# Routing by token tile beside the last dense block, and only the last two expert pairs summed by products

**Profiler page.** The page is one execution under the profiler, slowest core; times in us unless marked ns, Lnnn a source line. Parts: engine busy times, 40 slices in busy tenths (PEclk is TensorE's granted clock), DMA queues, the critical chain, the costliest instruction groups (busy, mean ns, idle before and its releaser), DMA issues.

```text
span 519.5 us, 6524 instructions
## 1 busy us (share of the span) xinstructions
PE 451.1 (87%) x2246; PEld 284.2 (55%) x2246; DVE 237.9 (46%) x617; ACT 143.7 (28%) x244; POOL 81.8 (16%) x82
## 2 busy tenths in 40 slices
PE   4899999999999699992789999999999998787821
PEld 3688888888888588892333334433433433233320
DVE  3736838347845744127243245336434622011196
ACT  3464336344262532654001110111111010111014
POOL 1403535002500300011111020110110011100000
PEclk9899999999999899995579999999999999899975
DMA  8523398622122139954779999999999999997624
GB/s 312 176 67 98 101 375 266 204 89 62 62 81 81 40 112 399 380 219 187 285 303 375 413 422 417 417 419 419 419 417 420 421 419 420 417 419 291 237 95 162
DMA packets 33402, 141.80 MB, mean 273 GB/s; under 512 B 5809, under 2 KB 6081, under 8 KB 21088
## 3 DMA queue, kind: packets, MB, share of 16 engines
q1 hardware_dynamic: 28224, 132.13, 64.5%
q0 software_dynamic: 4720, 9.14, 5.1%
q10 hardware_dynamic: 432, 0.19, 0.1%
HBM read 134.04 MB, written 14.68 MB: 286 GB/s over the span
## 4 chain that ended last, share of the span: by engine, by line
PE 74%; SPq 8%; DVE 8%; DMA 7%; issue 2%; ACT 1%; DVEq 0%; POOLq 0%; ACTq 0%
PE ps_bank L1713 17%; PE ps_bank L1662 11%; PE ps_bank L1664 11%; PE ps_bank L1663 11%; PE ps_bank L1741 8%; DMA sb_wgu<-in_w_expert_up 5%; SPq L637 3%; PE ps_bank L1724 3%; PE ps_bank L1546 3%; PE ps_bank L1706 3%; SPq L644 2%; SPq L634 2%; PE ps_bank L1557 2%; PE ps_bank L1628 2%; DVE sb_x L1456 1%
## 5 line engine op out<-in xcount | busy, mean ns | idle before, releaser
L1713 PE MATMUL ps_bank<-sb_wgu,sb_xsT 128*64 128x512 f32 x512 | 123.4, 622 | 10.0 <-DMA sb_wgu<-in_w_expert_up 9.1
L1713 PEld LDWEIGHTS ps_bank<-sb_wgu,sb_xsT 128*64 128x64 f32 x512 | 38.7, 142 | 77.2 <-issue 76.9
L1662 PE MATMUL ps_bank<-sb_w_hi,sb_hT_hi 128*128 128x512 f32 x176 | 71.7, 407 | 2.2 <-DVE sb_w_lo L1072 2.2
L1664 PE MATMUL ps_bank<-sb_w_hi,sb_hT_lo 128*128 128x512 f32 x176 | 69.7, 396 | 0.0
L1663 PE MATMUL ps_bank<-sb_w_lo,sb_hT_hi 128*128 128x512 f32 x176 | 69.6, 396 | 0.0
L1741 PE MATMUL ps_bank<-sb_wd,sb_actT 128*64 128x512 f32 x256 | 60.3, 613 | 9.0 <-DVE sb_actT L1417 5.1
L1072 DVE SCALAR_TENSOR_TENSOR sb_w_lo<-sb_w_raw,sb_gmix,sb_w_hi 128x512 fp32r<-128x512 f32 x44 | 38.2, 887 | 50.8 <-ACT sb_w_hi L770 50.7
L1411 DVE TENSOR_TENSOR sb_acts<-sb_silu_g,ps_bank 128x256 f32<-128x256 f32 x16 | 6.7, 421 | 117.4 <-ACT sb_silu_g L883 117.4
L770 ACT ACTIVATE sb_w_hi<-sb_w_raw,sb_gmix 128x512 fp32r<-128x512 f32 x44 | 31.4, 721 | 64.4 <-PE ps_bank L1664 38.5
L883 ACT ACTIVATE sb_silu_g<-ps_bank 128x256 f32<-128x256 f32 x16 | 6.2, 385 | 143.0 <-PE ps_bank L1713 143.0
L1007 POOL DMA_INDIRECT sb_xs<-hx_rows,sb_row_of x16 | 16.3, 1018 | 160.3 <-DVE sb_row_of L1347 141.8
(11 more groups left out here) (194 smaller groups left out, 584.8 us busy)
## 6 DMA issues: line engine op xcount, KB each, us to landing
sb_wgu<-in_w_expert_gate_up SPq DMA_DIRECT2D x32, 1024.0 KB, 16.1
sb_wgu<-in_w_expert_up SPq DMA_DIRECT2D x32, 1024.0 KB, 18.9
sb_wd<-in_w_expert_down SPq DMA_DIRECT2D x32, 1024.0 KB, 21.3
sb_w_raw<-in_w_in SPq DMA_DIRECT2D x44, 256.0 KB, 3.1
y_rows<-sb_wide SPq DMA_DIRECT2D x16, 256.0 KB, 4.1
sb_w_raw<-in_w_out SPq DMA_DIRECT2D x16, 256.0 KB, 2.7
sb_y_in<-y_rows SPq DMA_DIRECT2D x8, 512.0 KB, 7.2
sb_x<-in_x SPq DMA_DIRECT2D x4, 512.0 KB, 6.0
```

Of the source, the lines that this page charges most:

```text
L1662: pe.matmul(dst, high[:, k, tokens(t)], w_hi_of(g), start=first, stop=False)
L1664: ins = pe.matmul(dst, low[:, k, tokens(t)], w_hi_of(g), start=False, stop=last)
L1713: ins = pe.matmul(gate_up_bank[half, :], xsT[:, k, half], wgu[slot][:, :, k, :], start=(k == 0), stop=(k == ND - 1))
```

**Timings so far.**

| what | before |
|---|---|
| median of three runs | 518.68 us |
| the profiled execution's own time | 521.34 us |
| its span in the trace | 519.5 us |
| mean granted TensorE clock | 0.938 |
| TensorE (PE) busy | 451.1 us, 87% |
| VectorE (DVE) busy | 237.9 us, 46% |
| ScalarE (ACT) busy | 143.7 us, 28% |
| read from and written to memory | 134.04 MB, 14.68 MB |
| L1724, products of the token sums | 470 ns each |
| L1443, addition of one bank to x | x32, 685 ns each |

**Computes.**

```python
def reference(x, ...):                      # x: 1 x 512 tokens x 1024, float32
    h = rmsnorm(x, norm_mix_gain); proj = h @ w_in            # 1024 x 3072
    q, k, v, gate, u, vs = split(proj)
    ret = retention(q, k, v, gate, positions, ret_gn_gain)    # 4 heads, chunks of 128
    sgu = spatial_gating(gelu(u), gelu(vs), sgu_w, sgu_b, sgu_norm_gain)
    x = x + concatenate([ret, sgu]) @ w_out                   # 1024 x 1024
    x = x + hierarchical_moe(rmsnorm(x, norm_ffn_gain), ...)
    return rmsnorm(x, final_norm_gain)

def hierarchical_moe(t, ...):               # 4 groups of 8 experts, 2 experts a token
    group_logits = t @ w_rg + b_rg; gsel = one_hot(argmax(group_logits))
    exp_logits = t @ w_re + b_re            # those of the selected group are kept
    top_v, top_i = top_k(sel_logits, 2); gates = group_prob * softmax(top_v)
    for each of 32 experts:                 # gate, up: 1024 x 256, down: 256 x 1024
        y += (silu(t @ gate[e]) * (t @ up[e]) * gates[:, e]) @ down[e]
```

**Patch.** Steps 56 to 63, the last dense block, now run token tile by token tile; their high and low parts have places of their own (`late_hi`, `late_lo` in weight slot 3, beside rows `hx` of tiles 0 and 1). Transposes, logits, scale, routing and row stores of a tile come beside the block's products for the next tiles. Experts 1 and 2 load after the last piece of `w_out`, expert 3 around the end of the block, expert 4 after the first gather. Only pairs 14 and 15 are summed by products, from four banks, ordered by token tile; fourteen pairs are sent. Six of pair 14's sums are placed among the last four steps of pair 15's gate-up products, whose weights come in halves, and two before its transposes. Rows read back of tiles 0 and 1 are added beside pair 15's down products, the rest between the last sums, and a tile's final norm may start before the last tile's sum. The output's store comes ahead of the branch for crowded experts, which is not taken here.

```diff
-SUMMED = NGROUP - 1
+SUMMED = 2
...
+LATE = NSTEP - ND
+END = LATE + NT * ND
...
+        late = ring + 3 * slot_size
+        late_hi = place("late_hi", [P, RAW, R], F32R, late)
+        late_lo = place("late_lo", [P, RAW, R], F32R, late + 8 * KiB)
+        hx = [place(f"hx{t}", [P, D], F32, offset)
+              for t, offset in enumerate((late + 16 * KiB, late + 20 * KiB, arena + 4 * KiB,
+                                          arena + 8 * KiB))]
...
-        beside += [(58 + t, ("xT", t, 0)) for t in range(NT)]
-        beside += [(NSTEP - 1, ("logits", t, 0)) for t in range(2)]
-        beside += [(NSTEP, ("xT", t, 1)) for t in range(2)]
-        beside += [(NSTEP, ("logits", 0, 1)), (NSTEP, ("xT", 2, 1)), (NSTEP, ("logits", 1, 1)),
-                   (NSTEP, ("xT", 3, 1))]
-        beside += [(NSTEP, ("logits", t, half)) for t in (2, 3) for half in range(2)]
-        beside += [(NSTEP, ("ranks",))]
+        beside += [(LATE + 4 + 2 * t, ("xT", t, 0)) for t in range(NT)]
+        beside += [(LATE + 9, ("logits", 0, 0)), (LATE + 11, ("xT", 0, 1)),
+                   (LATE + 13, ("logits", 1, 0)), (LATE + 15, ("logits", 0, 1)),
+                   (LATE + 18, ("xT", 1, 1)), (LATE + 20, ("logits", 2, 0)),
+                   (LATE + 22, ("logits", 1, 1)), (LATE + 26, ("xT", 2, 1)),
+                   (LATE + 28, ("logits", 3, 0)), (LATE + 29, ("logits", 2, 1)),
+                   (END, ("xT", 3, 1)), (END, ("logits", 3, 1)), (END, ("ranks",))]
...
+            return isinstance(r, int) and GP * r + q >= SENT
...
-            down(2, 2, s_wd[1])
-            gate_up(3, 3, s_wgu[1])
+            aux.wait_read(sp, ("mT", NT - 2, 0))
+            aux.wait_read(sp, ("mT", NT - 1, 0))
+            for slot in (1, 2):
+                gate_up(slot, slot, s_wgu[slot // 2])
+                down(slot, slot, s_wd[slot // 2])
+            def store_hx(t):
+                sp.wait_ge(s_hx, t + 1)
+                sp.dma_start(hx_rows[tokens(t), :], hx[t][:]).then_inc(s_hxout, 16)
+            for t in range(NT - 1):
+                store_hx(t)
+            main.wait_full(sp, (NB - 1, NT - 1))
+            gate(3, 3, s_wgu[1])
+            store_hx(NT - 1)
+            up(3, 3, s_wgu[1])
+            sp.wait_ge(s_hxout, 16 * NT)
             down(3, 3, s_wd[1])
-            main.wait_full(sp, (NB - 1, NT - 1))
+            sp.wait_ge(s_xs[0], 16)
             gate_up(4, 4, s_wgu[2])
             down(4, 4, s_wd[2])
-            for t in range(NT):
-                sp.wait_ge(s_hx, t + 1)
-                sp.dma_start(hx_rows[tokens(t), :], hx[:, t, :]).then_inc(s_hxout, 16)
-            sp.wait_ge(s_xs[0], 16)
             main.wait_full(sp, ("logits", NT - 1))
...
-            group(NGROUP - 1, LAST - GP)
+            sp.wait_ge(s_gu, NPAIR - GP)
+            for half in range(2):
+                for i in range(2):
+                    for m, w in ((0, w_gate), (1, w_up)):
+                        sp.dma_start(wgu[i][:, m, half_rows(half)], w[NE - 2 + i][:, half_rows(half)]
+                                     ).then_inc(s_wlast[half], 16)
+            sp.wait_ge(s_down, 2 * (NPAIR - GP))
+            for i in range(2):
+                down(i, NE - 2 + i, s_wd[0])
...
+                if t == 2:
+                    act.wait_ge(s_wlo, NSTEP)
+                if t == NT - 1:
+                    main.wait_full(act, (NB - 1, NT - 1))
+                act.wait_ge(s_rstd, t + 1)
+                act.activation(hx[t][:], x[:, t, :], ACT.Copy, scale=stat[:, 5, t:t + 1]
                                ).then_inc(s_hx, 1)
...
+            def route(t):
...
+                residual(1, t)
+                if 0 < t < NT - 1:
+                    route(t - 1)
+                if t == NT - 1:
+                    route(NT - 2)
+                rstd(1, slice(t, t + 1), 1 + t + 1).then_inc(s_rstd, 1)
+            route(NT - 1)
...
-            def gate_pair(r, q):
-                after(dve, s_sum, r, SUMS, sums_before(r, q))
+            def gate_pair(n):
+                if n:
+                    dve.wait_ge(s_sum, SUMS * n)
                 spreading(P, s_spread)
+                if n:
+                    add_back(0)
+                    add_back(1)
                 for c in range(2):
-                    after(dve, s_yhi, r, 2, sums_before(r, q), c + 1)
+                    dve.wait_ge(s_yhi, 2 * n + c + 1)
                     gated_low(c, P, s_ylo)
-            def add(i, sem, banks=sum_bank):
+            def add(i, sem, banks=sum_bank, by_tile=False):
                 c, t = divmod(i, NT)
+                if by_tile:
+                    t, c = divmod(i, 2)
                 to = x[:, t, c * R:(c + 1) * R]
                 dve.tensor_tensor(to, banks[i % len(banks)][:, :], to, ALU.add).then_inc(sem, 1)
-            def add_pair(r, q, first=0, last=SUMS, banks=sum_bank):
+            def add_pair(first, last):
                 for i in range(first, last):
-                    after(dve, s_sum, r, SUMS, sums_before(r, q), i + 1)
-                    add(i, s_added, banks)
-            def add_back(pick):
-                for t in range(NT):
-                    dve.wait_ge(s_yin[t], 16 * TOPK)
+                    dve.wait_ge(s_sum, i + 1)
+                    add(i, s_added, last_sum_bank, True)
+            def add_back(t):
+                dve.wait_ge(s_yin[t], 16 * TOPK)
+                dve.wait_ge(s_added, 2 * t + 2)
+                for pick in range(TOPK):
                     if pick:
-                        dve.wait_ge(s_back, NT * (pick - 1) + t + 1)
+                        dve.wait_ge(s_back, TOPK * t + pick)
                     dve.tensor_tensor(x[:, t, :], y_in[:, pick, t, :], x[:, t, :], ALU.add
                                       ).then_inc(s_back, 1)
+            def add_last(t):
+                dve.wait_ge(s_back, TOPK * t + TOPK)
+                for c in range(2):
+                    dve.wait_ge(s_sum, SUMS * (SUMMED - 1) + 2 * t + c + 1)
+                    add(2 * t + c, s_added, last_sum_bank, True)
+            def finished(t):
+                rstd(2, slice(t, t + 1), 1 + NT + t + 1).then_inc(s_rstd2, 1)
+                dve.wait_ge(s_rstd2, t + 1)
+                dve.scalar_tensor_tensor(outrow[:, t, :], x[:, t, :], rstd_of(2, t), gain_row[:],
+                                         ALU.mult, ALU.mult).then_inc(s_out, 1)
...
-            dve.wait_ge(s_added, SUMS * (SUMMED - 1))
-            add_back(0)
-            add_back(1)
-            dve.wait_ge(s_back, TOPK * NT)
-            add_pair(NGROUP - 1, LAST - 1, banks=last_sum_bank)
+            dve.wait_ge(s_gain, 16)
+            add_last(0)
+            add_last(1)
+            add_back(2)
+            add_last(2)
+            finished(0)
+            add_back(3)
+            add_last(3)
+            for t in range(1, NT):
+                finished(t)
...
+            for turn in range(LATE, END + 1):
+                if turn < END:
+                    t, k = divmod(turn - LATE, ND)
+                    step(LATE + k, (t,))
+                while todo and todo[0][0] == turn:
                     do(todo.pop(0)[1])
...
+            def pair_sum(n, i):
+                pe.wait_ge(s_spread, n + 1)
+                pe.wait_ge(s_ylo, 2 * n + 1 + i % 2)
+                free = max(i - len(last_sum_bank) + 1, 0)
+                if SUMS * n + free:
+                    pe.wait_ge(s_added, SUMS * n + free)
+                token_sums(i, P, s_sum, last_sum_bank, True)
...
+                last = isinstance(r, int) and GP * r + q == NPAIR - 1
+                if last:
+                    pe.wait_ge(s_wlast[0], 64)
+                else:
+                    at_least(pe, s_wgu[q % GP], r, 64, 64 * (q // GP + 1))
                 def between(k):
+                    if last and k == 3:
+                        pe.wait_ge(s_wlast[1], 64)
+                    if last and k >= 4:
+                        pair_sum(0, 2 * (k - 4))
+                        pair_sum(0, 2 * (k - 4) + 1)
...
                     if k == 1 and comes(r, q + 3) and (not isinstance(r, int) or r + q):
                         pair_rows(r, q + 3)
-                    if 3 <= k < 3 + EARLY_SUMS // 2 and before_by_sums(r, q):
-                        for i in (2 * (k - 3), 2 * (k - 3) + 1):
-                            pair_sum(r, q - 1, i)
                 gate_up((2 * q % RING, 2 * q % RING + 1), between).then_inc(s_gu, 1)
                 if isinstance(r, int) and r + q == 0:
@@ -1789,16 +1854,13 @@
                 if before_by_sums(r, q):
                     for i in range(EARLY_SUMS, SUMS):
-                        pair_sum(r, q - 1, i)
-                elif comes(r, q + 1):
+                        pair_sum(0, i)
+                if comes(r, q + 1):
                     pair_half(r, q + 1, 0)
                     pair_half(r, q + 1, 1)
                 at_least(pe, s_act, r, GP, q + 1)
                 transposed_acts(s_at)
```

(127 more changed lines are left out.)

79 lines of the change are left out of this document (21 added, 58 removed).

**Forecast.** Expert-weight transfers bound the kernel from first gather to last weight, then a mostly VectorE chain. Terms: +1 (stream) - 4.7 - 0.5 (tail) = about -4 us, 3 trusted: 515.5 us, range 509.5 to 520.5.

**Outcome.** Run time went up by 1.2%.

The changed kernel took 524.86 us, median of four runs (524.00 to 526.28), beside 518.60 us for the kernel before. The ratio is 1.0115, with a 95% interval of 1.0086 to 1.0143. The profiled execution took 524.00 us (span 522.1 us), so it is close to its median, while the first trace of the kernel before is of an execution of 521.34 us, 2.7 us above its own. Trace against trace shows 2.6 us of the 6.3.

A forecast was written before the change was run, and what follows sets the result against it.

The forecast's parts named there:

- What bounds the stage: First gather to last weight: bound by transfers of expert weights, queues 0.99 busy at 410 GB/s between 320 and 480 us.
- The first gather 4 us earlier: Routing moved beside the last dense block: first gather, at 245.21 us before, expected some 4 us earlier.
- Expert 4 at 7.7 us: Expert 4, 3.15 MB, can no longer load ahead of the first gather: costs 7.7 us in the stream at 410 GB/s.
- The idle time that they fill: Queues' idle stretch at 260 to 265 us, with a part of 250 to 260 us, disappears: -4.5 us.
- Three more pairs sent at 1.9 us: Stream of weights: three more pairs sent, about 64 rows or 0.26 MB each, cost 1.9 us.
- Sum for the stream: At the last weight: -4 - 4.5 + 7.7 + 1.9 = +1 us.
- The tail at -5.2 us: Behind the last weight: four additions of rows read back beside down products, -4.7 us; earlier scaling of first rows, perhaps -0.5.
- down products end where they did: Tail: half the last gate-up products run before the last weight, six sums of pair 14 fill in; down products' end unchanged.
- The strongest way to the other side: First gather no earlier, as row stores and routing queue on VectorE and ScalarE, expert 4 late: stream +5 us, about 521 us.

**Why the prediction was wrong.**

The forecast was 515.5 us, faster by 3 us; measured were 524.86 us for 518.60. The main cause is that the stream of expert weights, which sets the time from the first gather to the last pairs, starts no more than 1 us earlier and has more to move behind its start: 3.5 MB of weights formerly came ahead of the first gather (39.5 for 43.0 MB in the traces), and 0.6 MB are sends of three more pairs. Pair 14's products start 7.0 us later counted from the gather. With expert 4's load alone moved behind the gather in the kernel before, nothing else touched, the kernel took 522.53 us for 519.58 (ratio 1.0054). With the new order of dense block, routing and loads alone it took 522.39 us for 518.16 (ratio 1.0069). The second cause is that the new tail, forecast at 5.2 us less, returns only 1 us: with the new sums and tail alone the kernel took 522.03 us for 518.16 (ratio 1.0043).

- **What bounds the stage: right.** I said that transfers of weights bound the kernel from the first gather to the last weight. From the 60th us behind the gather to pair 14 the transfer engines are 1.01 busy at 417 GB/s in the changed kernel and 1.02 at 419 GB/s in the one before, while TensorE's busy time fell from 144.42 us in 157.51 to 136.40 us in 164.85 without any gain. By the Trainium skill ("DMA: Bandwidth & Descriptors", section "Bandwidth") the largest load in its table, 16 MB on one core and issued from GpSimd, moved at 425 GB/s; the traces' 417 to 419 GB/s, of loads issued from SyncE, agree with a stream near its limit.
- **The first gather 4 us earlier: the step that failed first.** The last dense block took 31.4 us for 23.7 us (from its first product to its last; its start is 36 products of 0.227 us ahead of the first transposes of x in before, 15 in the changed kernel). That is three more groups of transposes and the logit products, seven of the eight half-tiles' logits at 0.81 us each. Behind the block it took 11.2 us to the gather (231.09 to 242.33 us) for 19.9 us (225.30 to 245.21), since tile 2's routing still ran there before tile 3's. From block start to gather: 42.7 us for 43.2 and 43.7 us. The gain is 0.5 to 1.0 us. I had named this work as moved into the block, and priced too little of it against the gain.
- **Expert 4 at 7.7 us: nearly right, a little small.** The mechanism was right, but a little of expert 3 is behind the gather too: 3.5 MB are 8.4 us at 417 GB/s. The idle time that they fill I took as 4.5 us; it was about 6.0 (an idle share of 0.11 for 0.41 in the first 20 us).
- **Three more pairs sent at 1.9 us: right within the noise.** With the new sums and tail alone the stream takes 1.6 us longer from gather to pair 14. Two traces of the kernel before differ there by 0.65 us.
- **Sum for the stream.** I had +1 us, and +5.1 of it behind the gather. Behind the gather 7.0 us are lost against the mean of before's two traces (224.85 for 217.8 us), and 0.7 us are won ahead of it: +6.3 us at pair 14's start. The terms above give 4 of the 7.0 (8.4 - 6.0 + 1.6). The other 3 us are about 1.3 MB that moved behind pair 14's start before and move ahead of it now, for which my sum had no term; a part comes back behind it, where pair 15 waits no more.
- **The tail at -5.2 us: "down products end where they did" failed.** From the start of the last down products to the last scaled rows it is 23.4 us (494.83 to 518.22) for 26.7 and 28.2 us, so the moved additions do save 3 to 5 us. But from pair 14's gate-up to the last down products it takes 27.65 us for 26.35 and 24.67 us, 2.1 us more than the mean. In before this holds waits of 2.83 and 1.15 us for pair 15's weights; without them both traces have 23.52 us. The changed kernel has no such wait and takes 4.1 us more: the eight sums of pair 14, 4.5 us in four pieces of 1.12 us, stand in the way of the last down products. With those products over 16 columns for 512 the kernel's ratio to before fell from 1.0115 to 1.0051, 3.3 us; at equal clocks in pair 14 two traces show 1.8 us of it. Then the four additions of rows read back (4.87 us) end 1.7 us behind the down products, and the first sum waits for the low part of y behind them (2.52 us). The end of the last scaled rows to the end of the span grew from 3.1 to 3.9 us, for which no run was made. From pair 14's gate-up to the end: 54.9 us for 56.1 and 55.9 us.
- **The strongest way to the other side: its condition came, not its reason.** I named a gather that comes no earlier while expert 4 loads late, and about 521 us. The gather did come no earlier, yet not because row stores and routing queued on VectorE and ScalarE: the work taken in made TensorE's block 7.7 us longer. The 521 us also do not follow from my own terms: 5 us in the stream less 5.2 us in the tail is 518.5 us. That way needs the lost tail gain, 4.1 us, and 1.9 us more in the stream to come near what was measured.

Against my terms the gather is 3.3 us off, the stream behind it 1.9 and the tail 4.1. Both large misses are of one kind: a gain was counted from the length of moved work, without the whole of what it displaced on the engine that took it in.

Stream and tail together make +6.3 - 1.1 = +5.2 us of the measured 6.3; the rest is within what one execution of a kernel differs from another (518.33 us median, 516.47 to 521.56 in ten runs of the kernel before).

**What to carry to other kernels.**

Where a stream of transfers bounds the stage behind, count the bytes that still have to move at the moment when the stream starts and the idle time that they can fill; a start 1 us earlier is worth 0.4 MB at 417 GB/s, one expert here is 3.15 MB. Work moved from behind a block into it is a gain only on the engine that is idle there: 8.7 us saved behind the dense block cost 7.7 us in it, as the transposes and logits went to TensorE, which was busy for 40.00 of the 40 us from 190 to 230 us. And before a trace is compared with another, look where its execution lies among the runs; intervals between events of one trace hold up better than their places on the clock (the two traces of one kernel differ by 2.5 us at the first gather and by 0.65 us from there to pair 14).

**What the runs showed that I had not expected.**

- The same gathers and sends, with the rows on other partitions, took 6.5 us more in the stream (231.38 for 224.85 us) with the same bytes on the queues (132.13 and 9.72 MB in both executions); the rate of the last stretch fell from 417 to 398 GB/s.
- The first gather takes 4.47 us where the transfer engines are 0.36 busy during it, 4.39 us where they are 0.63 busy, and 8.40 us beside the load of one expert, where they are 1.01 busy. So issuing that expert's load early moved the time by an unresolved 0.6 us, where 3.15 MB had seemed to be worth 7.6 us.
- The clock of the changed kernel's pair 14, which began after a wait of 2.04 us for weights, was granted at 0.72 on average in its first 6 us, between its levels of 1.2 and 2.4 GHz, and the 32 gate-up products took 8.78 us. With pair 14's sums over 16 columns the wait was 0.57 us, the clock 1.00, and they took 7.09 us. In the changed kernel with expert 4 issued ahead of the gather the wait was 1.92 us, and the clock was 1.00 and the time 7.09 us all the same. So the same products differ by 1.7 us in two traces whose waits differ by 0.1 us.
